# A context norm ended in the next feed-forward, and dense seams handed over in two halves of the tokens

### What does this kernel compute?

```python
x = half_ffn_sublayer(x, mod_lat, 0, ffn_wi[i, 0], ffn_wo[i, 0], g[0], b[0])
if ctx_in_live:                                   # layer 0 alone
    ctx_s = half_ffn_sublayer(ctx_s, mod_ctx, 0, ffn_wi[i, 0], ffn_wo[i, 0], g[0], b[0])
h = modulate(x, mod_lat, 1)
if kind == 0:
    y, yc = window_sink_attention(h, modulate(ctx_s, mod_ctx, 1), ...)
else:
    y = fourier_mix(h, fourier_wo[f])
x = post_norm_update(x, y, mod_lat, 1, g[1], b[1])
x = half_ffn_sublayer(x, mod_lat, 2, ffn_wi[i, 1], ffn_wo[i, 1], g[2], b[2])

def half_ffn_sublayer(x, mod, j, wi, wo, g, b):
    y = 0.5 * swiglu(modulate(x, mod, j), wi, wo)
    return post_norm_update(x, y, mod, j, g, b)   # layer_norm(ALPHA * x + gate * y, g, b)
```

### What does the change do?

Four operands of the second block (`x2`, `x3`, `x4`, `x5`) become `LhsByTiles`: all features of token tile 0, then all of tile 1, in two halves of the features each. The stage ahead finishes tile 0 before tile 1 (`ResidualRows`, and `FeedForward` with `ends`), the stage behind begins with tile 0 (`FeedForward` with `starts`, and the Fourier stage). Two operands are written into a memory of their own (`xu`). Every norm of tile 0 is finished with half of its centring on VectorE (`finish`). The last gain is divided between GpSimd and VectorE, and the store is by tiles. The context's norm gets its own memory for statistics; its roots run in the tail of the experts' last group, its centring in the next feed-forward. `ResidualRows` also serves the first block's output projection, which so gets the new order too.

```diff
+class LhsByTiles(Lhs):
...
+    def pe(self, s):
+        for t in range(NT):
+            for q, use in enumerate(self.use[t]):
+                s.wait_ge(("ld", "ident"), self.ready[t], self.k.empty(use))
+                for i in range(KH):
+                    kk = q * KH + i
+                    last = s.e.transpose(self.k.ps(use[0])[:, i * P:i * P + P], self.src[:, t, kk * P:kk * P + P],
+                                         self.m["ident"][:])
+                s.then_inc(last, "pe_turn", (self.name, "turned", t, q))
...
+            yield
+            if t == 0:
+                yield
+
+    def act(self, s):
+        scale, shift = self.affine
+        for t in range(NT):
+            for q, use in enumerate(self.use[t]):
+                if t == 0 or q == 1:
+                    s.wait_ge((self.name, "turned", t, q), *self.affine_ready, *self.scratch_free)
+                    if t:
+                        s.wait_ge((self.name, "lo", 0, q))
+                    for i in range(KH):
+                        kk, c = q * KH + i, slice(i * P, i * P + P)
+                        s.then_inc(s.e.activation(self.m["ex"][:, q, c], self.k.ps(use[0])[:, c], ACT.Identity,
+                                                  bias=shift[:, kk:kk + 1], scale=scale[:, kk:kk + 1]), "act_out",
+                                   ("bank", *use), (self.name, "scaled", t, q))
+                if t == 0:
+                    self.upper(s, t, q)
+            if t:
+                for q in range(2):
+                    self.upper(s, t, q)
+            yield
+            if t == 0:
+                yield
...
 class Norm:
...
+        if late:
+            own = self.m["da_g"]
+            self.bn = own[:, 0:12 * NT].rearrange("p (t h n) -> p t h n", t=NT, h=2)
...
+    def finish(self, s, t):
+
+        self.var(s, t)
+        self.shift(s, t)
         s.wait_prev()
         part = self.x[:, t, 0:BANK]
...
+    def act(self, s, t):
+        self.root(s, t)
+        self.centre(s, t, BANK)
...
+class LateRoot(Stage):
...
     def act(self, s):
         for t in range(NT):
+            self.norm.root(s, t)
+        yield
...
+class LateCentre(Stage):
...
+class LastGain(Gain):
+
+
+    def pool(self, s):
+        self.tile(s, 0, "pool_out")
+        yield
+
+    def dve(self, s):
+        self.tile(s, 1, "dve_out")
+        yield
...
 class ResidualRows(Rows):
...
+    def pe(self, s):
+        hi, lo = self.lhs.dst
+        order = [(0, part, t) for part in range(2) for t in range(NT)] + [(1, part, t) for t in range(NT) for part in range(2)]
+        for c, part, t in order:
...
+        yield "tile"
+        yield "tile"
+        s.mark((self.name, "pe"))
+
     def act(self, s):
-        yield from super().act(s)
-        self.residual.norm.act(s)
+        for n in (self.n[0][0], self.n[0][1], self.n[1][0]):
+            self.k.split_hi(s, n + SPLIT_SLOTS)
+        self.residual.norm.act(s, 0)
+        yield "tile"
+        self.k.split_hi(s, self.n[1][1] + SPLIT_SLOTS)
+        self.residual.norm.act(s, 1)
+        yield "tile"
         s.mark((self.name, "act"))
...
 class FeedForward(Stage):
...
+        if self.ends:
+            i = self.n - 2
+            yield "up", i + 1, 0
+            yield "tick", i, 0
+            yield "turn", i, 0
+            yield "up", i + 1, 1
+            yield "tick", i, 1
+            yield "turn tile", i + 1, 0
+            yield "down tile", i, 0
+            yield "turn tile", i + 1, 1
+            yield "tick", i, 2
+            yield "down tile", i + 1, 0
+            yield "down tile", i, 1
+            yield "down tile", i + 1, 1
...
-            if what == "up":
+            if what == "up" and i == 0 and self.starts:
+                self.first_up(s, tuple((part, q) for q in range(2)))
...
         if self.late:
-            for _ in range(4):
-                yield "rest"
+            s.mark((self.name, "act"))
+            return
         self.k.warm(s, ACT.Sqrt)
         self.act_tail(s)
-        self.residual.norm.act(s)
-        if self.late:
-            self.k.warm(s, ACT.Silu)
+        yield "sqrt"
+        self.residual.norm.act(s, 0)
+        yield "tile"
+        if self.ends:
+            self.k.split_hi(s, self.n_down[self.n - 1] + SPLIT_SLOTS)
+        self.residual.norm.act(s, 1)
+        yield "tile"
...
 class Store(Stage):
...
-        s.wait_ge(*self.ready)
-        s.dma(self.d["out"][0].rearrange("(t p) n -> p t n", p=P), self.k.tok("x"), "stored", "stored")
-        s.wait_ge("stored")
+        for t in range(NT):
+            s.wait_ge((self.gain, t))
+            s.dma(self.d["out"][0][t * P:t * P + P, :], self.k.tok("x")[:, t, :], "stored", ("stored", t))
+        s.wait_ge(("stored", NT - 1))
...
         self.experts = Experts(k, "experts", gathered, x, split, (self.expert_up, self.expert_down), [("ctx_ffn", "pe")],
-                               [("ctx_ffn", "dve"), ("ctx_ffn", "act")],
+                               [("ctx_ffn", "dve")],
                                "slots")
...
-        go(self.mix0, self.fold_f2, self.x2, self.gain_2)
...
+        go(self.fold_f2)
+        for _ in steps(self.mix0):
+            next(x2)
...
-        paced(self.x_ffn2, chain(self.mod1a), self.mod1a.steps())
-        go(self.fold_3, self.x3, self.gain_3)
-        warm(ACT.Silu)
+        paced(self.x_ffn2, chain(self.mod1a), self.mod1a.steps(), early=[x2], fold=[self.fold_3], tile=[x3])
         go(self.rows_10)
-        paced(self.x_ffn3, chain(self.mod1b), self.mod1b.steps())
-        go(self.fold_4, self.x4, self.gain_4, self.fourier, self.rows_11)
+        paced(self.x_ffn3, chain(self.mod1b), self.mod1b.steps(), early=[x3], fold=[self.fold_4], tile=[x4])
+        for _ in steps(self.fourier):
+            next(x4)
+        next(x4)
+        go(self.rows_11)
...
```

More of the change, by code:

```diff
@@ L1223, in last, with root, centre, __init__ @@
         part = self.x[:, t, 0:BANK]
-        s.then_inc(s.e.tensor_scalar(part, part, self.m["rstd"][:, t:t + 1], self.m["nb"][:, t:t + 1], ALU.mult,
-                                     ALU.add), "dve_out", (self.name, "centred", t))
+        s.then_inc(s.e.tensor_scalar(part, part, self.rstd[:, t:t + 1], self.nb[:, t:t + 1], ALU.mult, ALU.add),
+                   "dve_out", (self.name, "centred", t))
+    def root(self, s, t):
+        rstd = self.rstd[:, t:t + 1]
+        s.wait_ge((self.name, "var", t))
+        s.then_inc(s.e.activation(rstd, rstd, ACT.Sqrt), "act_out", (self.name, "root", t))
+    def centre(self, s, t, first, *names):
+        part = self.x[:, t, first:]
+        s.wait_ge((self.name, "shift", t))
+        s.then_inc(s.e.activation(part, part, ACT.Identity, bias=self.nb[:, t:t + 1], scale=self.rstd[:, t:t + 1]),
+                   "act_out", (self.name, "acted", t), *names)
+    def act(self, s, t):
+        self.root(s, t)
+        self.centre(s, t, BANK)
+class LateRoot(Stage):
+    def __init__(self, k, name, norm):
+        super().__init__(k, name)
+        self.norm = norm
     def act(self, s):
         for t in range(NT):
[L1229 to L1235, removed]
+            self.norm.root(s, t)
+        yield
+class LateCentre(Stage):
+    def __init__(self, k, name, norm):
+        super().__init__(k, name)
+        self.norm = norm
+    def dve(self, s):
+        yield
+        for t in range(NT):
+            self.norm.shift(s, t)
+        yield
+    def act(self, s):
+        yield
+        for t in range(NT):
+            self.norm.centre(s, t, 0, (self.norm.name, "centred", t))
+        yield
 class Gain(Stage):
@@ L1253, in dve, with pool, tile @@
         yield
+class LastGain(Gain):
+    def pool(self, s):
+        self.tile(s, 0, "pool_out")
+        yield
+    def dve(self, s):
+        self.tile(s, 1, "dve_out")
+        yield
+    def tile(self, s, t, sem):
+        part = self.x[:, t, :]
+        s.wait_ge(*self.norm.centred(t), *self.rows.ready())
+        s.then_inc(s.e.tensor_tensor(part, part, self.m["row_g"][:], ALU.mult), sem)
+        s.wait_prev()
+        s.then_inc(s.e.tensor_tensor(part, part, self.m["row_b"][:], ALU.add), sem, (self.name, t))
 class GainRows(Stage):
@@ L1313, in dve @@
-        self.residual.norm.last(s)
+        self.k.split_lo(s, self.n[0][0] + SPLIT_SLOTS)
+        self.k.split_lo(s, self.n[0][1] + SPLIT_SLOTS)
+        self.half_tile(s, 0, 0)
+        self.half_tile(s, 1, 0)
+        self.k.split_lo(s, self.n[1][0] + SPLIT_SLOTS)
+        self.half_tile(s, 0, 1)
+        self.residual.norm.finish(s, 0)
+        yield "tile"
+        self.half_tile(s, 1, 1)
+        yield "tile"
+        self.residual.norm.finish(s, 1)
+        self.k.split_lo(s, self.n[1][1] + SPLIT_SLOTS)
@@ L2101, in steps @@
         yield "second", 0, 0
-        for i in range(self.n):
+        for i in range(self.n - 2 if self.ends else self.n):
             if i + 1 < self.n:
@@ L2133, in plan @@
         self.k.use_ring([4, 5, 6, 7, 0, 1, 2, 3])
-        self.plan_tail()
+        yield from self.plan_tail()
```

(97 more changed lines are left out.)

233 lines of the change are left out of this document (167 added, 66 removed).

### Where does the old version spend its time?

How to read it: one execution, slowest core, us unless ns; L and a number is a source line. 1 busy time by engine, 2 the same in 40 slices (tenths; PEclk the granted TensorE clock), 3 DMA queues, 4 the chain that set the end, 5 groups by cost and what they waited for, 6 DMA issues and landing times.

```text
span 2165.5 us, 24701 instructions
## 1 busy us (share of the span) xinstructions
PE 2001.6 (92%) x9742; PEld 1661.2 (77%) x9742; DVE 1550.4 (72%) x1906; ACT 1001.1 (46%) x1164; POOL 199.1 (9%) x264
## 2 busy tenths in 40 slices
PE   6999999889999899999989998688999899888996
PEld 5989778678877778788768886467887788777885
DVE  4667774778666788779867778877877887766544
ACT  4444564354345566644344344564343443344342
POOL 1000000000000000001011100451110111000000
PEclk9999999999999899999989999799999999989999
DMA  7656454446554898777568854116886698434550
GB/s 284 215 170 237 151 181 175 163 154 231 197 175 156 336 349 305 271 272 255 173 213 277 285 190 143 40 54 216 309 287 223 220 317 288 176 117 160 190 193 21
DMA packets 252051, 453.03 MB, mean 209 GB/s; under 512 B 11872, under 2 KB 141152, under 8 KB 251936
## 3 DMA queue, kind: packets, MB, share of 16 engines
q1 hardware_dynamic: 224848, 359.17, 47.6%
q0 software_dynamic: 26400, 90.12, 11.9%
q10 hardware_dynamic: 688, 2.16, 0.3%
HBM read 450.35 MB, written 1.05 MB: 208 GB/s over the span
## 4 chain that ended last, share of the span: by engine, by line
PE 81%; DVE 11%; ACT 4%; issue 2%; DMA 1%; POOL 1%; ACTq 0%; DVEq 0%; SPq 0%
PE bank L2158 32%; PE bank L2185 15%; PE bank L481 13%; PE bank L547 5%; PE bank L1788 4%; PE bank L1811 3%; DVE lo L269 3%; ACT hi L260 1%; PE bank L2169 1%; PE bank L2039 1%; POOL work L952 1%; PE bank L345 1%; DVE bn L1195 1%; PE bank L1680 1%; DVE work L1291 1%
## 5 line engine op out<-in xcount | busy, mean ns | idle before, releaser
L269 DVE TENSOR_TENSOR lo<-raw,hi 128x2048 fp32r<-128x2048 f32 x330 | 752.0, 2286 | 280.7 <-ACT hi L260 279.1
L260 ACT ACTIVATE hi<-raw 128x2048 fp32r<-128x2048 f32 x330 | 628.2, 1910 | 308.0 <-PE bank L2185 171.0
L2158 PE MATMUL bank<-hi,xt_hi 128*128 128x512 f32 x1008 | 403.9, 401 | 9.7 <-DVE xt_lo L404 9.7
L2158 PE MATMUL bank<-hi,xt_lo 128*128 128x512 f32 x1008 | 396.9, 394 | 0.0
L2158 PE MATMUL bank<-lo,xt_hi 128*128 128x512 f32 x1008 | 396.0, 393 | 0.0
L2158 PEld LDWEIGHTS bank<-hi,xt_hi 128*128 128x128 f32 x1008 | 191.8, 190 | 49.6 <-issue 11.4
L2158 PEld LDWEIGHTS bank<-hi,xt_lo 128*128 128x128 f32 x1008 | 191.3, 190 | 41.6
L2158 PEld LDWEIGHTS bank<-lo,xt_hi 128*128 128x128 f32 x1008 | 192.1, 191 | 38.8 <-issue 0.2
L2185 PE MATMUL bank<-hi,ht_hi 128*128 128x512 f32 x504 | 165.7, 402 | 6.0 <-DVE ht_lo L2250 6.0
L2185 PE MATMUL bank<-hi,ht_lo 128*128 128x512 f32 x504 | 161.6, 394 | 0.0
L2185 PE MATMUL bank<-lo,ht_hi 128*128 128x512 f32 x504 | 161.4, 394 | 0.0
(11 more groups left out here) (389 smaller groups left out, 3261.1 us busy)
## 6 DMA issues: line engine op xcount, KB each, us to landing
raw<-in_ffn_wi SPq DMA_DIRECT2D x220, 512.0 KB, 4.9
raw<-in_w SPq DMA_DIRECT2D x68, 1024.0 KB, 6.6
raw<-in_ffn_wo SPq DMA_DIRECT2D x55, 1024.0 KB, 5.0
raw<-in_w_in SPq DMA_DIRECT2D x40, 1024.0 KB, 5.1
spare<-in_mod_w POOLq DMA_DIRECT2D x76, 512.0 KB, 6.2
b<-in_mod_w POOLq DMA_DIRECT2D x68, 512.0 KB, 5.3
raw<-in_w SPq DMA_DIRECT2D x32, 512.0 KB, 4.5
raw<-in_w_branch SPq DMA_DIRECT2D x12, 1024.0 KB, 5.0
```

Of the source, the lines that this page charges most:

```text
L260: s.then_inc(s.e.activation(self.m["hi"][:, n % SPLIT_SLOTS, 0:used], self.raw(n)[:, 0:used], ACT.Copy), "act_hi", ("hi", n))
L269: s.then_inc(s.e.tensor_tensor(self.m["lo"][:, n % SPLIT_SLOTS, 0:used], self.raw(n)[:, 0:used], self.m["hi"][:, n % SPLIT_SLOTS, 0:used]. ...
L2158: last = s.e.matmul(ps[:], a[:, kk, tok], b[:, j, :], start=(kk == 0 and p == 0), stop=(kk == KD - 1 and p == 2))
```

### How fast was the old version?

| | before |
|---|---|
| median of 3 runs | 2167.94 us |
| profiled execution's own time | 2167.28 us |
| its span | 2165.5 us |
| TensorE (PE) busy | 2001.6 us (92%) |
| VectorE (DVE) busy | 1550.4 us (72%) |
| ScalarE (ACT) busy | 1001.1 us (46%) |
| DMA, mean over the span | 209 GB/s |
| share of the chain that ended last | PE 81%, DVE 11%, ACT 4%, issue 2%, DMA 1%, POOL 1% |
| mean granted TensorE clock | 0.962 of full speed |

### What was expected?

The prediction took TensorE, busy 92% of the span, to set the time; savings of 14 us at seams, 6 us at the end, 3 us for the context norm and 1 us made 24 us, giving 2144 us, range 2130 to 2157.

### What happened to the run time?

Change in run time: -0.68%.

The changed kernel takes 2152.74 us (median of 4 runs, 2152.05 to 2154.33), against 2167.17 us for the kernel before on the same chip: a ratio of 0.9932, 95% interval 0.9915 to 0.9949. That is 14.4 us faster, inside the range given, and 60% of the 24 us that the sum had promised. The profiled execution took 2152.05 us.

What follows compares the result with a forecast made beforehand.

Steps and rivals of the forecast that it cites:

- the sum: All predicted savings together: seams 14 us, end 6 us, context norm 3 us, output projection and clock 1 us; 24 us.
- the norm of the context: At the start of the experts: two table loads of 1.28 us and the centring leave, counted as 3 us saved.
- the four seams: Behind the attention: 3 us at each of two mixing-projection seams, 3 us between feed-forwards, 5 us before Fourier; 14 us saved.
- the end: After the last matmul: one tile's gain moves to GpSimd, one tile's residual and norm remains, store halved; 6 us saved.
- weight transfers also bound that start: At the start of the experts: weight transfers named as another limit, with 3 us counted for the context norm.
- the one ahead of the Fourier stage: Seam before the Fourier stage, which had waited for the whole operand: 5 us saved.
- The way to a slower kernel that the prediction named: Second tile's root behind first tile's operand and a weight split: 2 us at four seams, about 2176 us; slower 0.05.
- The output projection and the clock: First block's output projection and fewer slow-clock matmuls: may give 1 us.

### Why the time came out so: inside the range, by other terms

The prediction, 2144 us with a range of 2130 to 2157 us, held the measured 2152.74 us and its direction, but the gain was 14.4 us and not 24, and it came from another place than foretold: the norm of the context had been counted at 3 us and brought 13, the four seams had been counted at 14 us and cost 2 to 3, the end had been counted at 6 us and brought 4. That the time lies in the range is luck as much as insight, since the first two errors, some 10 and 16 us, go opposite ways.

**The main cause is the context's norm.** With that part alone put into the kernel before, the time went from 2168.22 to 2155.0 us, 13.2 us (8.0 to 13.9 us by the interval of the ratio), and the whole change takes 2152.74 us. The prediction had counted 3 us for it: two table loads and the centring, the instructions that leave. The term was mis-sized by a factor of about four, because it priced those instructions and not what stood behind them. ScalarE runs in order, so from 693.4 to 702.1 us no weight was split, no raw slot came free, and for 10 us not one byte of weights was transferred; 14.9 us lay between two issues of transfers, and lie 5.9 us apart now. TensorE paid later: at the start of the experts it stood still for 10.0 of 80 us at a granted clock of 0.91 of full speed, and with the norm's part alone for 3.5 of 73 us at 0.97. The prediction had set the transfers down as a second limit that would remain ("weight transfers also bound that start"); it was the norm that held them up. This chain is read from the traces; the run with the norm's part alone moved the norm as a whole, and its parts were not measured one by one.

**The four seams, 14 us foretold, cost 2 to 3 us.** Counted at the same matmul, the lead over the kernel before falls from 13.7 us ahead of them to 11.3 us behind them (12.0 to 9.1 us in another run with the same seams), and stays at 13.5 us where they are undone. The overlap of one tile's up-projection with the other tile's norm works: in the first seam 5.0 and 2.4 us of waiting became 2.6 and 2.9 us. What the sum had left out is what the new order pushes behind the seam. In three seams TensorE now waits 2.1 to 2.2 us because the second chunk was given a bank whose product VectorE has yet to read, behind a weight split; in the two with a modulation it then waits 1.9 and 2.3 us for the low half of the hidden tile, because the gain comes later, the gain rows' load waits for the gain, and the modulation's weights wait on GpSimd behind that load. Three of the seams so became 2.6, 1.8 and 0.9 us longer; only the one ahead of the Fourier stage kept its gain, 4.0 us where 5 had been foretold. Shown by undoing both: with the gain rows loaded behind the modulation's weights and other banks for the second chunk, the kernel takes 2136.03 us, 16.7 us below the changed one, and the lead grows by 15.0 us over the four seams. So the 14 us were a fair price of the overlap; the step that failed was to count nothing for the work that it postpones. Other banks alone give nothing (2154.05 us), since what is won there is waited for the hidden tile, 5.4 us in place of 1.9 and 2.3; with the gain rows alone loaded later the kernel took 2151.48 us, within a spread of 12 us. The way to a slower kernel that the prediction named, engines in order and the second tile's work behind the first's, is the right kind of mechanism; but the place it named, the second tile's root, was not where it happened.

**The end, 6 us foretold, gave 4.0.** The last matmul's wait for the hidden tile, 1.4 us before, is gone, and from the end of the last matmul to the end of the program it takes 13.2 us, 15.8 before: tile 1's matmuls of the last two chunks, and not of the last alone, now stand behind those of tile 0, and VectorE has its first residuals beside them. The order of the matmuls alone does this: with that order undone and the divided gain and the store by tiles left in, it takes 16.0 us. From the first residual to the end nothing was won, 20.02 us and 19.88 before. One gain of two passes left VectorE (2.4 us) and the last store is shorter, 3.0 us from the end of the gain to the end of the program and not 4.5. But finishing tile 0's norm first takes VectorE 1.6 us ahead of tile 1, about 1 us more than before, and GpSimd's half of the gain stretches two additions of tile 1 from 0.69 to 2.62 and 1.40 us, 2.6 us together. With that gain back on VectorE both take 0.69 us again, and the stretch takes 19.4 us, in one execution. In the time as a whole little of the 4.0 us shows, since the seams lost more than half as much: without both, the kernel takes 2153.89 us, ratio 0.9936 (0.9922 to 0.9950), with them 0.9932 (0.9915 to 0.9949).

**The output projection and the clock, 1 us,** can't be told from the variation between executions. That variation is large: from the context's feed-forward to the experts' last group, the same code wins 5.9 to 12.1 us of lead in seven single executions, so the exact share of the context norm, beyond its 13.2 us against the kernel before, stays open by some microseconds.

The Trainium skill, Perfetto Trace Analysis, Matmuls, says that independent matmul groups should rotate through the banks so that emptying one overlaps filling the next. The trace agrees, with 2.1 to 2.2 us in each of three seams where the rotation came back too early: the change takes two more banks out of a ring of four, between the first chunk and the second.

### What carries over to other kernels?

Price a piece of work on an in-order engine by what waits behind it, above all a weight split that frees a transfer's slot: eight short instructions of a norm on ScalarE cost 13.2 us, and for 10 us nothing was transferred. When an overlap at a seam is computed, follow the work that it postpones to the next wait: here the gain, then a load that waits for it, then the transfers behind that load in the same queue; and see which buffers the new order takes out of a shared ring. When a correct overlap brings nothing, list the waits on both sides: of two that are new, what is won at the first can be waited again at the second (2154.05 us with the first gone, 2136.03 us with both). And measure an end from the last matmul: a window that begins with the first residual begins earlier when the residual does, and hid 4.0 us here.

### What of the hardware was not expected

An addition on VectorE with both inputs in on-chip memory, 0.69 us alone, took 2.62 us while GpSimd ran a pass over two inputs of the same memory, and ended 0.55 us after that pass (2139.28 against 2138.73 us); the next one took 1.40 us and again ended 0.55 us after GpSimd's pass (2142.03 against 2141.48 us). A multiplication between them that reads one input from a matmul's bank took 0.67 us, as ever. The Trainium skill, SBUF — State Buffer, on the two separate sides of SBUF, says that VectorE with two inputs in SBUF and a GpSimd operation that reads SBUF share a port pair that whoever starts first holds for the whole instruction, while the other stands still. The trace agrees: the wait ends with GpSimd's instruction both times, and the one-input operation isn't touched.
